# Two kernels in one launch: the first attention in steps of two heads

## The chip, the cores and the metric

One core of a Trainium2 chip runs the whole program once. The metric is the device time in microseconds of one launch, the median of several runs, and less is better. Everything is float32. The core's engines are named as the trace names them: PE is TensorE (PEld its weight loads), DVE is VectorE, ACT is ScalarE, POOL is GpSimd, SP the engine that starts most transfers.

## The reference, cut to what matters

The program computes two blocks behind each other on 512 tokens of width 1024: a differential attention with a mixture of experts behind it, and then a second mixer with a Fourier part and a neighbourhood attention. The change touches the first attention alone:

```
def diff_attention(x, w_in, q_gain, k_gain, lq1, lk1, lq2, lk2, subln, w_out, lambda_init):
    H, dh = DA_HEADS, DA_HEAD_DIM                      # 8, 64
    q, k, v = jnp.split(x @ w_in, [2 * H * dh, 4 * H * dh], axis=-1)
    q = rmsnorm(q.reshape(B, T, H, 2, dh), q_gain) * (dh ** -0.5)
    k = rmsnorm(k.reshape(B, T, H, 2, dh), k_gain)
    v = v.reshape(B, T, H, 2 * dh)
    for s in range(0, T, QBLOCK):                      # 4 tiles of 128 rows
        e = s + QBLOCK
        sc = jnp.einsum('bqhcd,bkhcd->bhcqk', q[:, s:e], k[:, :e])
        sc = jnp.where(dist >= 0, sc - slopes[:, None, None, None] * dist, -jnp.inf)
        p = jax.nn.softmax(sc, axis=-1)
        pd = p[:, :, 0] - lam * p[:, :, 1]
        outs.append(jnp.einsum('bhqk,bkhe->bqhe', pd, v[:, :e]))
    o = rmsnorm(jnp.concatenate(outs, axis=1), subln) * (1.0 - lambda_init)
    return o.reshape(B, T, H * 2 * dh) @ w_out
```

Each head has two score matrices (c = 0 and 1) over 64 dimensions, and the values are multiplied once, by the difference of the two softmaxes.

## The kernel before, in words

The program is written out by hand: each engine has one list of instructions, and semaphores tie the lists together. In the first attention all engines walk the same table, `attention_steps(s)`, which names the pieces of work of step s in order; each engine does its share of a piece where the table names it, so the table is the order of PE, DVE and ACT at once. There are 32 head pieces m = 8 t + h: row tile t (0 to 3) and head h (0 to 7). A row tile t sees 128 (t + 1) keys; this is called the width below, 128, 256, 384 or 512. The pieces of one m:

- `scores`: PE multiplies q and k into one buffer of two PSUM banks, `sc` (L983): one matmul for c = 0 on rows 0 to 63 of the array and one for c = 1 on rows 64 to 127, so the array is used as two tiles of 64 rows, marked 64*128 in the trace. All other matmuls of the stage use the full 128 rows. A float32 matmul is two instructions in the trace, a transpose one. DVE then adds the distances and takes the minimum, which is the negated maximum of the scores, from PSUM to `s_buf` (L1994, one instruction for each c), and frees the buffer. ACT takes the exponentials and their sums (L1490, one for each c).
- `pd`: DVE forms two reciprocals and a ratio (L2000 to L2002) and then the difference of the two halves (L2006).
- `pdT`: PE transposes it in t + 1 blocks (L842) into a bank `tp`, ACT copies it to `pT` (L1496).
- `pv`: PE multiplies by the values (L1000), t + 1 blocks, into a quarter of a bank `mm`; four heads fill one bank, called an o unit here. The pv waits for ACT's copy, and the first of four also claims the bank.

Beside these stand pieces that fill PE: the last six column units of the value projection, in pieces of two matmuls (`v`, L969, four instructions) while s < 16, and from s = 16 on the output projection of a row tile (`w_out`, L1021, also in pieces of two matmuls, 8 tiles of four pieces). When an o unit is full, DVE scales it into `o_sb` (`o_raw0`, `o_raw1` and, once, `o_first`, all L2016) and so frees its bank. After both units of a row tile, ACT squares (L1500), DVE takes means and POOL a power, DVE scales (`o_norm`, L2027), PE transposes the 8 heads (`oT0`, `oT1`, L842) and ACT copies them (L1507). DVE adds a full w_out unit to x (`x_add0`, `x_add1`, L2034).

There are two `sc` buffers, two `tp` banks and two `mm` banks. Each kind is used in strict turns: piece number n waits until number n - 2 is free.

```
def claim(eng, c, n, more=0):
    if n >= 2:
        eng.wait_ge(free[c][n % 2], more + n // 2)
```

The numbers are handed out by walking the same table. The v units, the o units and the w_out units share the two `mm` banks. Before the change step s holds scores(s), pd(s - 1), pdT(s - 2), a piece of w_out and pv(s - 3). Behind step 33 only w_out pieces, the transposes of the context (`cxT`, with ACT's scaled copies L1521) and of the normalised rows (`xT2`) are left, among them the squares that ACT takes of the finished rows (`norm2_first`, L1476). Then come the router and the experts.

SP's list starts transfers behind semaphores of this stage: the weights of the first experts behind the last v units, the last scores and the last w_out units.

Of the kernel before, what the change touches and what calls it, by code (L numbers as in the profile page):

```python
# [16 lines left out]
TT = SEQ // P  # L17
# [5 lines left out]
HEADS, DH = 8, 64  # L23
# [49 lines left out]
V_STEPS = 16  # L73
# [13 lines left out]
        build(nc, ctx, A, out)  # L87


def attention_steps(s):  # L90


    todo = []
    pair, second = divmod(s, 2)
    if s == 14:
        todo.append(("oT0", 0))
    if s < V_STEPS:
        todo.append(("v", 3 * pair + second))
    if s == 14:
        todo.append(("oT1", 0))  # L100
    if s < TT * HEADS:
        todo.append(("scores", s))
    if s == 10:
        todo.append(("o_first", 0))
    if 1 <= s <= TT * HEADS:
        todo.append(("pd", s - 1))
    if 2 <= s < TT * HEADS + 2:
        todo.append(("pdT", s - 2))
    if 16 <= s < TT * HEADS + 16:
        todo.append(("w_out", s - 16))  # L110
    if 3 <= s < TT * HEADS + 3:
        todo.append(("pv", s - 3))
    if s < V_STEPS and second:
        todo.append(("v", 3 * pair + 2))
    for name, at in (("o_raw0", 6), ("o_raw1", 10), ("o_mean", 11), ("o_norm", 12), ("oT0", 14), ("oT1", 14),
                     ("x_add0", 19), ("x_add1", 23)):
        t, rest = divmod(s - at, HEADS)
        if 0 <= t < TT and rest == 0 and (name, t) not in todo:
            todo.append((name, t))
    if s == HEADS * TT + 5:  # L120
        todo.append(("ctx", 0))
    if HEADS * TT + 7 <= s < HEADS * TT + 11:
        todo.append(("cxT", s - HEADS * TT - 7))
    if s == HEADS * TT + 6:
        todo.append(("norm2_first", 0))
    if s == HEADS * TT + 8:
        todo.append(("norm2", 0))
    if HEADS * TT + 11 <= s < HEADS * TT + 15:
        todo.append(("xT2", s - HEADS * TT - 11))
    return todo  # L130


ATTENTION_STEPS = HEADS * TT + 16


def moe_steps():
# [110 lines left out]
def build(nc, ctx, A, out):  # L247
# [175 lines left out]
    def book_behind(*place):  # L423
        for j in QK_T_BEHIND.get(place, []):
            book("tp", "qkT", j)
        if place in ADA_ROWS_BEHIND:
            book("tp", "ada_rows", ADA_ROWS_BEHIND[place])
# [10 lines left out]
    for i in (16, 17):  # L438
        book_behind("unit", i)
    for s in range(ATTENTION_STEPS):  # L440
        for name, m in attention_steps(s):
            if name == "scores":
                book("sc", "scores", m)
            elif name == "v" and m % 4 == 0:
                book("mm", "proj", UNITS_FIRST + m // 4)
            elif name == "pdT":
                book("tp", "pdT", m)
            elif name == "pv" and m % 4 == 0:
                book("mm", "o", m // 4)
            elif name in ("oT0", "oT1"):  # L450
                book("tp", "oT", 2 * m + int(name[-1]))
            elif name == "w_out" and m % 4 == 0:
                book("mm", "w_out", m // 4)
            elif name == "xT2":
                book("tp", "xT2", 2 * m)
                book("tp", "xT2", 2 * m + 1)
            elif name == "cxT":
                book("tp", "cxT", m)
# [370 lines left out]
    def _(pe):  # L829
# [128 lines left out]

        for s in range(ATTENTION_STEPS):
            for name, m in attention_steps(s):  # L960
                t, h = divmod(m, HEADS)
                if name == "v":
# [421 lines left out]
    def _(act):  # L1384
# [95 lines left out]
        S.activation(lam[:, 2:4], lam[:, 0:2], ACT.Exp).then_inc(lam_exp, 1)  # L1480
        for s in range(ATTENTION_STEPS):
            for name, m in attention_steps(s):
                t, h = divmod(m, HEADS)
                if name == "v" and m % 4 == 3:
# [257 lines left out]
    def _(dve):  # L1742
# [238 lines left out]

        for s in range(ATTENTION_STEPS):
            for name, m in attention_steps(s):
# [733 lines left out]
```

## Time and profile before

| | us |
|---|---|
| median of 3 runs | 930.6 (930.52 to 930.89) |
| span of the profiled execution, first to last instruction | 927.6 |
| what lies around the span in the median run | 3.0 |
| PE busy in the span | 903.8 (97%) |
| DVE, ACT, POOL busy | 364.6, 215.0, 165.1 |
| first attention | about 149 to 311 of the span |

The page gives no time of its own for the profiled execution beside its span. Times below are microseconds from the start of the span. PE's busy time counts a matmul from its start to its modelled end, and these overlap: the distance from one start to the next is what counts for a sum.

### The profile page before, as it was taken

What the parts mean: (1) busy time and instruction counts of PE and PEld (TensorE: products, weight loads), DVE (VectorE), ACT (ScalarE), POOL (GpSimd) and SP (SyncE); (2) the same over time, 40 slices, a digit from 0 to 9 for tenths busy, and PEclk for the clock granted to TensorE, in tenths of its full rate; (3) what the DMA queues carried; (4) which work ended last, traced back from release to release, by engine and by line L of the source; (5) the groups of instructions that cost most, each with busy time, mean ns of one, the idle gap of its engine ahead of it and who ended that gap; (6) DMA issues with size and microseconds to landing.
All of it is one profiled execution on the core that took longest, in us unless ns stands there. A gap on an engine that the chain in (4) does not pass through costs nothing.

```text
span 927.6 us, 13379 instructions
## 1 busy us (share of the span) xinstructions
PE 903.8 (97%) x5548; PEld 509.0 (55%) x5548; DVE 364.6 (39%) x802; ACT 215.0 (23%) x468; POOL 165.1 (18%) x159
## 2 busy tenths in 40 slices
PE   7999999999999989999999999999999999999998
PEld 3588874445565443343343333344688888755553
DVE  1765542357664463210210210047545543444431
ACT  2211213345555200010110110123202111632310
POOL 3212220000003044130230200042202211440000
PEclk9999999999999999999999999999999999999999
DMA  9935559024010978999999999961472012600002
GB/s 330 306 109 182 182 194 398 21 91 182 1 46 0 313 187 308 401 407 428 425 420 427 423 426 427 400 205 41 120 196 91 24 45 58 216 1 1 1 12 79
DMA packets 71453, 188.47 MB, mean 203 GB/s; under 512 B 31184, under 2 KB 31840, under 8 KB 65120
## 3 DMA queue, kind: packets, MB, share of 16 engines
q1 hardware_dynamic: 62416, 162.41, 47.4%
q0 software_dynamic: 5488, 18.37, 5.4%
q10 hardware_dynamic: 3488, 6.82, 1.9%
q8 instruction: 45, 0.74, 0.3%
q14 instruction: 16, 0.13, 0.0%
HBM read 168.70 MB, written 18.89 MB: 202 GB/s over the span
## 4 chain that ended last, share of the span: by engine, by line
PE 88%; DVE 4%; DMA 2%; POOL 2%; ACT 2%; issue 2%; SPq 0%; DVEq 0%; POOLq 0%; ACTq 0%
PE psum L920 20%; PE psum L1114 18%; PE psum L1135 8%; PE psum L1021 6%; PE psum L842 6%; PE psum L1265 5%; PE psum L946 5%; PE psum L969 5%; PE psum L983 3%; PE psum L1000 2%; PE psum L1333 2%; PE psum L1048 1%; PE psum L1227 1%; PE psum L1365 1%; POOL qk_st L2505 1%
## 5 line engine op out<-in xcount | busy, mean ns | idle before, releaser
L1114 PE MATMUL psum<-ring,buf_a 128*32 128x512 f32 x1536 | 169.0, 592 | 3.5 <-issue 3.5
L1114 PEld LDWEIGHTS psum<-ring,buf_a 128*32 128x32 f32 x1536 | 60.8, 110 | 107.4 <-issue 107.1
L1135 PE MATMUL psum<-ring,buf_c 128*32 128x512 f32 x768 | 86.1, 593 | 0.4 <-issue 0.4
L2578 POOL DMA_INDIRECT buf_b<-xq_d,o_sb x48 | 51.7, 1077 | 159.6 <-DVE buf_a L2193 129.6
L2216 DVE TENSOR_TENSOR buf_c<-buf_c,psum 128x512 f32<-128x512 f32 x12 | 13.1, 1088 | 156.4 <-PE psum L1114 156.4
L2505 POOL TENSOR_TENSOR qk_st<-qk_st,half 128x8 f32<-128x8 f32 x26 | 43.6, 1678 | 158.3 <-DVE qk_st L2275 72.9
L920 PE MATMUL psum<-ring,buf_a 128*128 128x256 f32 x320 | 70.9, 380 | 0.0
L920 PE MATMUL psum<-ring,buf_b 128*128 128x256 f32 x288 | 64.8, 380 | 0.0
L920 PEld LDWEIGHTS psum<-ring,buf_a 128*128 128x128 f32 x320 | 60.1, 190 | 8.2 <-issue 0.4
L1021 PE MATMUL psum<-ring,buf_b 128*128 128x512 f32 x128 | 59.8, 594 | 0.0
L1841 DVE TENSOR_TENSOR s_buf<-s_buf,psum 128x512 f32<-128x512 f32 x52 | 35.3, 686 | 61.2 <-PE psum L920 57.8
L920 PEld LDWEIGHTS psum<-ring,buf_b 128*128 128x128 f32 x288 | 53.9, 190 | 7.5 <-issue 0.6
L1135 PEld LDWEIGHTS psum<-ring,buf_c 128*32 128x32 f32 x768 | 26.5, 110 | 54.1 <-issue 54.1
L1265 PE MATMUL psum<-ring,buf_b 128*128 128x512 f32 x112 | 49.0, 595 | 0.2 <-ACT s_buf L1721 0.2
L1490 ACT ACTIVATE s_buf<-s_buf,nmx 128x128 f32<-128x128 f32 (+3 forms) x64 | 35.4, 554 | 55.2 <-DVE nmx L1994 55.2
L946 PE MATMUL psum<-ring,buf_b 128*128 128x512 f32 x96 | 44.9, 619 | 2.4 <-DMA ring<-in_da_w_in 2.4
L1994 DVE CUSTOM_DVE_ANT_0 s_buf<-psum,g_x 128x128 f32<-128x128 f32 (+3 forms) x64 | 28.9, 488 | 44.7 <-PE psum L983 44.6
L969 PE MATMUL psum<-ring,buf_b 128*128 128x512 f32 x96 | 44.8, 597 | 1.6 <-DVE o_sb L2016 0.9
L1265 PEld LDWEIGHTS psum<-ring,buf_b 128*128 128x128 f32 x112 | 21.0, 190 | 26.6 <-issue 26.0
L842 PEld LDWEIGHTS psum<-ident,pd 128*128 128x128 f32 x184 | 21.3, 141 | 23.8 <-issue 17.0
L842 PE MATMUL psum<-ident,pd 128*128 128x128 f32 x184 | 31.2, 283 | 2.2 <-DVE pd L2282 1.6
L1816 DVE TENSOR_TENSOR ring<-ring 128x1024 f32<-128x1024 f32 x23 | 27.9, 1219 | 10.4 <-PE psum L920 10.3
(302 smaller groups left out, 1159.2 us busy)
## 6 DMA issues: line engine op xcount, KB each, us to landing
ring<-in_moe_w_gate SPq DMA_DIRECT2D x16, 2048.0 KB, 12.2
ring<-in_moe_w_up SPq DMA_DIRECT2D x16, 2048.0 KB, 15.0
ring<-in_moe_w_down SPq DMA_DIRECT2D x16, 2048.0 KB, 16.0
ring<-in_w_in SPq DMA_DIRECT2D x7, 2048.0 KB, 15.2
ring<-in_w_ada SPq DMA_DIRECT2D x6, 2048.0 KB, 9.5
ring<-in_da_w_in SPq DMA_DIRECT2D x5, 2048.0 KB, 21.3
y_d<-ring POOLq DMA_DIRECT2D x1, 5632.0 KB, 21.9
y_d<-buf_b ACTq DMA_DIRECT2D x11, 512.0 KB, 11.4
```

Of the source, the lines that this page charges most:

```text
L842: last = transpose(buf("tp", n)[:, g * P:(g + 1) * P], block_in, ident[:])
L920: last = mm(out_bank[:, a * 256:(a + 1) * 256], still, moving, start=(k == 0), stop=(k == KD // 2 - 1))
L946: last = mm(buf("mm", n), hT[:, k, t * P:(t + 1) * P], slot(W_IN + c)[:, k, :], start=(k == 0), stop=(k == KD - 1))
L969: last = mm(buf("mm", n), hT[:, k, t * P:(t + 1) * P], slot(W_IN + c)[:, k, :], start=(k == 0), stop=(k == KD - 1))
L1021: last = mm(buf("mm", n), oT[:, k, t * P:(t + 1) * P], slot(W_OUT[c])[:, k, :], start=(k == 0), stop=(k == KD - 1))
L1114: last = mm(buf("mm", n)[rows, :], x_part[:, j, k, :], slot(moe_load(q, m, r))[:, k, :], start=(k == 0), stop=(k == KD - 1))
L1135: last = mm(buf("sc", n)[rows, m, :], hidT[:, s % 3, f * P + SUB * j:f * P + SUB * (j + 1)], slot(moe_load(q, 2, r), FC)[:, f, m * CH:(m + ...
L1265: last = mm(buf("sc", n)[:, a, :], mixT[:, k, t * P:(t + 1) * P], w[:, k, :], start=(k == first), stop=(k == first + 3))
L1490: last = S.activation(sc, sc, ACT.Exp, bias=nmx[:, m % 2, c:c + 1], scale=-1.0, accum_out=den[:, m % 2, c:c + 1])
L1841: V.tensor_tensor(two(part[out]) if dst is None else dst, two(part[left]), two(bank(f, j, step)), ALU.add).then_inc(sum_done[f], 1)
L2505: G.tensor_tensor(dst, src, half[:, 0:width], ALU.pow).then_inc(signal, 1)
L2578: pool.indirect_dma_start(out=xg[:, s % 2, j * 256:(j + 1) * 256], out_offset=None, in_=xn_quarters, in_offset=bass.IndirectOffsetOnAxis(a ...
```

## The change

The table is now walked in pairs. Step i holds heads 2i and 2i + 1: both scores, both pd (on DVE behind both reductions, on ACT both exponentials stand ahead of the copies), the two transposes of the preceding pair, the filling work, and the two value products of the same preceding pair. `tail_steps` holds what was at the end of a step before, the evacuations of DVE among it; it stands behind the pv pieces while there are any.

```
-def attention_steps(s):
+def attention_steps(i):
+    first, second = 2 * i, 2 * i + 1
     todo = []
-    pair, second = divmod(s, 2)
-    if s == 14:
+    if first == 14:
         todo.append(("oT0", 0))
-    if s < V_STEPS:
-        todo.append(("v", 3 * pair + second))
-    if s == 14:
+    if first < V_STEPS:
+        todo.append(("v", 3 * i))
+    if first == 14:
         todo.append(("oT1", 0))
-    if s < TT * HEADS:
-        todo.append(("scores", s))
-    if s == 10:
+    if first < V_STEPS:
+        todo.append(("v", 3 * i + 1))
+    if first == 10:
         todo.append(("o_first", 0))
-    if 1 <= s <= TT * HEADS:
-        todo.append(("pd", s - 1))
-    if 2 <= s < TT * HEADS + 2:
-        todo.append(("pdT", s - 2))
-    if 16 <= s < TT * HEADS + 16:
-        todo.append(("w_out", s - 16))
-    if 3 <= s < TT * HEADS + 3:
-        todo.append(("pv", s - 3))
-    if s < V_STEPS and second:
-        todo.append(("v", 3 * pair + 2))
-    for name, at in (("o_raw0", 6), ("o_raw1", 10), ("o_mean", 11), ("o_norm", 12), ("oT0", 14), ("oT1", 14),
-                     ("x_add0", 19), ("x_add1", 23)):
+    for s in (first, second):
+        if s < TT * HEADS:
+            todo.append(("scores", s))
+    for s in (first, second):
+        if s < TT * HEADS:
+            todo.append(("pd", s))
+    for s in (first, second):
+        if 2 <= s < TT * HEADS + 2:
+            todo.append(("pdT", s - 2))
+    if first < V_STEPS:
+        todo.append(("v", 3 * i + 2))
+    for s in (first, second):
+        if 16 <= s < TT * HEADS + 16:
+            todo.append(("w_out", s - 16))
+        if s < TT * HEADS + 2:
+            continue
+        todo += tail_steps(s)
+    t, rest = divmod(first - 14, HEADS)
+    if 1 <= t < TT and rest == 0:
+        todo += [("oT0", t), ("oT1", t)]
+    for s in (first, second):
+        if 2 <= s < TT * HEADS + 2:
+            todo.append(("pv", s - 2))
+    for s in (first, second):
+        if s < TT * HEADS + 2:
+            todo += tail_steps(s)
+    return todo
+
+def tail_steps(s):
+    todo = []
+    for name, at in (("o_raw0", 6), ("o_raw1", 10), ("o_mean", 11), ("o_norm", 12), ("x_add0", 19), ("x_add1", 23)):
         t, rest = divmod(s - at, HEADS)
-        if 0 <= t < TT and rest == 0 and (name, t) not in todo:
+        if 0 <= t < TT and rest == 0:
             todo.append((name, t))
...
-ATTENTION_STEPS = HEADS * TT + 16
+ATTENTION_STEPS = HEADS * TT // 2 + 8
```

No instruction is added or taken away; only their order on PE, DVE and ACT changes. The lines of the changed kernel stand 22 further down (L983 is L1005 there).

PE at the first heads of row tile 2, scores of width 384, before. In these rows `buf_d,buf_c` are the scores, `ident,pd` the transposes, `ring,buf_b` the output projection and `buf_a,pT` the value products:

```order
L983 MATMUL psum<-buf_d,buf_c 128x384 x2
L842 MATMUL psum<-ident,pd 128x128 x2
L1021 MATMUL psum<-ring,buf_b 128x512 x2
L1000 MATMUL psum<-buf_a,pT 128x128 x2
L983 MATMUL psum<-buf_d,buf_c 128x384 x2
L842 MATMUL psum<-ident,pd 128x128 x2
L1021 MATMUL psum<-ring,buf_b 128x512 x2
L1000 MATMUL psum<-buf_a,pT 128x128 x2
```

And now:

```order
L1005 MATMUL psum<-buf_d,buf_c 128x384 x4
L864 MATMUL psum<-ident,pd 128x128 x4
L1043 MATMUL psum<-ring,buf_b 128x512 x4
L1022 MATMUL psum<-buf_a,pT 128x128 x4
L1005 MATMUL psum<-buf_d,buf_c 128x384 x4
L864 MATMUL psum<-ident,pd 128x128 x6
```

Two heads' scores stand behind each other, and the value products now follow the transposes of the same heads, with two pieces of the output projection between.

DVE in the step of head 18, where it evacuates the o unit of heads 12 to 15 (`o_sb<-psum,rden`); `s_buf,nmx` is the reduction of new scores, `pd<-s_buf,ratio` the end of a head's difference. Before:

```order
L1994 ISA s_buf,nmx<-psum,g_x 128x384
L1994 ISA nmx 128x1
L1994 ISA s_buf,nmx<-psum,g_x 128x384
L1994 ISA nmx 128x1
L2000 RECIPROCAL rden<-den 128x1
L2001 RECIPROCAL ratio<-den 128x1
L2002 SCALAR_TENSOR_TENSOR ratio<-den,lam,ratio 128x1
L2006 SCALAR_TENSOR_TENSOR pd<-s_buf,ratio 128x384
L2016 TENSOR_TENSOR o_sb<-psum,rden 128x512
```

Now (two more reductions stand ahead of these rows):

```order
L2016 ISA s_buf,nmx<-psum,g_x 128x384
L2016 ISA nmx 128x1
L2022 RECIPROCAL rden<-den 128x1
L2023 RECIPROCAL ratio<-den 128x1
L2024 SCALAR_TENSOR_TENSOR ratio<-den,lam,ratio 128x1
L2028 SCALAR_TENSOR_TENSOR pd<-s_buf,ratio 128x384
L2022 RECIPROCAL rden<-den 128x1
L2023 RECIPROCAL ratio<-den 128x1
L2024 SCALAR_TENSOR_TENSOR ratio<-den,lam,ratio 128x1
L2028 SCALAR_TENSOR_TENSOR pd<-s_buf,ratio 128x384
L2038 TENSOR_TENSOR o_sb<-psum,rden 128x512
```

The evacuation stood behind two reductions and one head's difference; it stands behind four reductions and the differences of both heads, and PE's next o unit begins in the same step instead of in the next.

PE near the end of the stage, `ident,o_sb` being the transposes of row tile 3 and `ident,buf_d` those of the context. Before:

```order
L1021 MATMUL psum<-ring,buf_b 128x512 x8
L842 MATMUL psum<-ident,o_sb 128x128 x8
L1021 MATMUL psum<-ring,buf_b 128x512 x2
L842 MATMUL psum<-ident,buf_d 128x128 x4
L1021 MATMUL psum<-ring,buf_b 128x512 x2
L842 MATMUL psum<-ident,buf_d 128x128 x4
```

Now:

```order
L1043 MATMUL psum<-ring,buf_b 128x512 x12
L864 MATMUL psum<-ident,buf_d 128x128 x4
L864 MATMUL psum<-ident,o_sb 128x128 x8
L1043 MATMUL psum<-ring,buf_b 128x512 x2
L864 MATMUL psum<-ident,buf_d 128x128 x4
L1043 MATMUL psum<-ring,buf_b 128x512 x2
```

One more piece of the output projection and the first context transposes stand ahead of the transposes of `o_sb` now, and only one piece of the projection, the first that needs them, stands behind.

## Rows read from the trace of the kernel before

**Rows 1.** The page: the span.

```profile
span 927.6 us, 13379 instructions
```

**Rows 2.** 149 to 311 us: busy PE, PEld, DVE, ACT, POOL, granted clock, DMA.

```profile
149.00:311.00 162.00, 160.43 (x667) 84.53 (x666) 86.92 (x301) 74.82 (x204) 12.91 (x14) 1.00 0.27 104
```

**Rows 3.** What PE waited for, 149 to 312 us: total, times, longest.

```profile
PE psum L969 <- DVE o_sb L2016: 0.9, 1, 0.9
PE psum L969 <- ACT buf_a L1402: 0.7, 1, 0.7
```

**Rows 4.** The same of its weight loads, 149 to 312 us.

```profile
PEld psum L842 <- DVE buf_c L1978: 0.4, 1, 0.4
```

**Rows 5.** PE in order of time, one step of width 512: start, us.

```profile
252.25 1.13 PE L983 MATMUL psum<-buf_d,buf_c 64*128 64x512 f32 x4
253.31 0.66 PE L842 MATMUL psum<-ident,pd 128*128 128x128 f32 x4
253.80 1.88 PE L1021 MATMUL psum<-ring,buf_b 128*128 128x512 f32 x4
255.52 1.05 PE L1000 MATMUL psum<-buf_a,pT 128*128 128x128 f32 x8
256.50 1.13 PE L983 MATMUL psum<-buf_d,buf_c 64*128 64x512 f32 x4
```

**Rows 6.** PE in order of time, where no scores are left.

```profile
279.59 1.05 PE L1000 MATMUL psum<-buf_a,pT 128*128 128x128 f32 x8
280.48 1.88 PE L1021 MATMUL psum<-ring,buf_b 128*128 128x512 f32 x4
```

**Rows 7.** VectorE, its start behind the scores of 252.25.

```profile
253.42 0.69 DVE L1994 CUSTOM_DVE_ANT_0 s_buf<-psum,g_x 128x512 f32<-128x512 f32 x1 [0.38 <-PE psum L983]
```

**Rows 8.** VectorE in order of time, width 384.

```profile
229.31 0.56 DVE L1994 CUSTOM_DVE_ANT_0 s_buf<-psum,g_x 128x384 f32<-128x384 f32 x1 [0.47 <-PE psum L983]
...
230.27 0.16 DVE L2000 RECIPROCAL rden<-den 128x1 f32<-128x1 f32 x1
...
230.78 0.62 DVE L2006 SCALAR_TENSOR_TENSOR pd<-s_buf,ratio 128x384 f32<-128x384 f32 x1
```

**Rows 9.** ScalarE in order of time, width 384.

```profile
230.39 0.62 ACT L1490 ACTIVATE s_buf<-s_buf,nmx 128x384 f32<-128x384 f32 x1 [2.02 <-DVE nmx L1994]
...
231.51 0.19 ACT L1490 ACTIVATION_READ_ACCUMULATOR s_buf<-s_buf,nmx 128x1 f32 x1
231.60 0.46 ACT L1496 COPY pT<-psum 128x384 f32<-128x384 f32 x1
```

**Rows 10.** VectorE in order of time, width 128.

```profile
164.49 0.29 DVE L1994 CUSTOM_DVE_ANT_0 s_buf<-psum,g_x 128x128 f32<-128x128 f32 x1 [3.05 <-PE psum L983]
...
164.91 0.16 DVE L2000 RECIPROCAL rden<-den 128x1 f32<-128x1 f32 x1
```

**Rows 11.** ScalarE in order of time, width 128.

```profile
165.03 0.40 ACT L1490 ACTIVATE s_buf<-s_buf,nmx 128x128 f32<-128x128 f32 x1 [3.31 <-DVE nmx L1994]
...
165.82 0.24 ACT L1496 COPY pT<-psum 128x128 f32<-128x128 f32 x1
```

**Rows 12.** Groups of VectorE by shape, 149 to 312 us: busy us, mean ns.

```profile
L2016 DVE TENSOR_TENSOR o_sb<-psum,rden 128x512 f32<-128x512 f32 x8 | 5.5, 690 | 11.8 <-PE psum L1000 8.5 <-PE psum L842 3.3
...
L2027 DVE TENSOR_TENSOR o_sb<-o_sb,o_st 128x1024 f32<-128x1024 f32 x4 | 4.9, 1221 | 1.2 <-POOL o_st L2505 1.2
...
L2006 DVE SCALAR_TENSOR_TENSOR pd<-s_buf,ratio 128x128 f32<-128x128 f32 x8 | 2.8, 352 | 0.3
```

**Rows 13.** Groups of ScalarE by shape, 149 to 312 us.

```profile
L1507 ACT ACTIVATE buf_b<-psum,sub_gain 128x512 f32<-128x512 f32 x8 | 5.2, 685 | 6.8 <-PE psum L842 6.8
...
L1521 ACT ACTIVATE buf_d<-psum,mod_sh,mod_g 128x256 f32<-128x256 f32 x8 | 4.0, 559 | 0.5 <-PE psum L842 0.5
```

**Rows 14.** PE, the first products behind a wait.

```profile
176.95 1.99 PE L969 MATMUL psum<-ring,buf_b 128*128 128x512 f32 x4 [0.68 <-ACT buf_a L1402]
```

**Rows 15.** 635 to 650 us, columns as in the second group.

```profile
635.00:650.00 15.00, 13.27 (x43) 6.39 (x42) 9.45 (x20) 5.30 (x11) 3.71 (x4) 1.00 0.01 1
```

## Prediction

> **What bounds the kernel now.** I read the span first [rows 1], then the stretch of the first attention: PE has a matmul in flight for 160.4 of its 162 us, DVE and ACT about half of it, at the full granted clock of 1.00 [rows 2]. PE waits for others there only twice, 0.9 and 0.7 us [rows 3], beside small waits of its weight loads such as 0.4 for the normalised rows [rows 4]. So the stage lasts as long as PE's instructions take. The stage behind it begins when the last output projections are added, so what the stage gains or loses should reach the end.
>
> Where PE itself loses time stands in the distances between starts. Eight value products take 280.48 - 279.59 = 0.89, 0.11 each, when full-array work follows [rows 6], but 0.98 when scores follow (255.52 to 256.50) [rows 5]: 0.09 lost. Four projections of 512 columns take 255.52 - 253.80 = 1.72, 0.43 each. The scores are two slots of 512 columns, both 64-row tiles side by side, so 0.86 would do, and they take 253.31 - 252.25 = 1.06: 0.20 lost. The four transposes behind them take 0.49 instead of 4 x 0.11: 0.05 lost. Together **0.35 us for each stay of PE in the 64-row form**, entered and left 32 times now.
>
> **The change, part by part.**
>
> *Fewer changes of form.* 16 stays go, 16 x 0.35 = **5.6 us saved**, if the second pair of score slots runs as closely as full-array work does. The trace has no two heads behind each other; bounds: 0.25 a stay (the second head still exposes a weight load of 0.10) to 0.40, so 4.0 to 6.4. I take 5.6, as each piece of it is read at the edge of a stay. The Trainium skill says that a change of tiling mode drains TensorE ("TensorEngine Tiling (Array Packing)", Key Properties) and gives the drain as about 128 cycles ("TensorE: Matmul & The Clock Gate", Part 2); an estimate by these pages is 2 x 0.053 x 16 = 1.7 us at 2.4 GHz, which would leave the total 3.9 us longer than my sum. The rows hold exposed weight loads too, so they are used.
>
> *The copy of the transposes.* pv used to come a full step behind its transposes. Now it comes in the same step, and ACT makes its copy behind the exponentials of both new heads. From the end of the first head's scores, the chain is: 0.22 to DVE's start (0.11 behind the next PE start at 253.31, and 0.10 for leaving the form) [rows 5, 7]; reduction R; 0.12 to ACT's start at 230.39 (from 229.31 + 0.96) [rows 8, 9]; twice E; copy C; 0.04 hand-over. R is 0.42 at width 128 and 0.96 at 384, E 0.79 and 1.21, C 0.24 and 0.46 [rows 8 to 11], R and E being counted from the first start to the start of what follows; between and beyond I draw a line (R 0.70, 1.23; E 1.00, 1.42; C 0.35, 0.57 at 256, 512). PE covers it with the second scores S (0.21, 0.43, 0.64, 0.85 by width), the transposes T of two heads (0.11 each and 0.16 for the form) and the filling: one v piece, 1.72, in steps 0 to 7, two w_out pieces, 3.44, from step 8.
>
> Width 128, steps 1 and 2: chain 2.62, cover 0.21 + 0.38 + 1.72 = 2.31: wait 0.31 each. Step 4 (new heads 256, transposes of 128): 3.32 against 2.53: 0.79. Steps 5 and 6: 3.43 against 2.75: 0.68 each. At 384 4.22 against 4.89, at 512 5.03 against 5.32: covered. **Sum 2.8.**
>
> *The evacuation of an o unit.* Each pv with m divisible by 4 claims the bank of the o unit before it (bank turns: v or w_out, o, v or w_out, o). That unit was filled at the end of the preceding step, and DVE empties it behind both reductions and both pd. Before, it did so a step ahead of the claim. Chain from the end of the first scores: 0.22 + R + 0.12 + 2E + 0.13 (sums read, hand-over: 231.51 + 0.19 - 231.60 and 0.03) + 0.51 of small DVE work (230.27 to 230.78) + P + 0.69 + 0.04, with P 0.35, 0.49, 0.62, 0.75 [rows 8, 9, 12]. Step 3 (width 128; DVE's own two pd, 1.72, are longer there than ACT's second exponentials): 4.13 against 2.31, wait 1.82. Step 7 (256): 4.90 against 2.75, 2.15. Step 9 (384): 5.71 against 4.89, 0.82. Step 13 (512): 6.53 against 5.32, 1.21. In steps 11 and 15 the transposes of o_sb stand just ahead of the pv; DVE may overwrite o_sb only behind them: 0.20 + 0.04 + 0.69 + 0.04 = 0.97 each. **Sum 7.9.**
>
> *The transposes of o_sb.* In step 7 they come first, but `o_norm` (1.22 [rows 12]) stands behind pd(13): 0.22 + 0.70 + 0.12 + 2.00 + 0.13 + 0.51 + 0.49 + 1.22 + 0.04 = 5.43 against 2.75 + 0.68 of copy wait + 0.10 + 0.89 of products: wait 1.0. Near the end (step 19) the first context transpose goes ahead of them, so the second one of o_sb needs the bank that ACT is to clear by two scaled copies (2 x 0.56 [rows 13]): 0.20 + 1.12 + 0.04 less the 0.44 of the first: 0.9. And the projection that needs them follows at once, where one piece stood between: 0.20 + 0.04 + 0.69 [rows 13] + 0.04: 1.0. **Sum 2.9.**
>
> *Restarts.* The first products behind a wait expose a weight load: four take 1.99, not 1.88 [rows 14]. 14 waits x 0.1 = **1.4** (bounds 0 and 1.5).
>
> *Waits that go.* The two of now fall away with their restarts, 1.8, and of the small ones [rows 4] half a us, an estimate: PE arrives later everywhere. **2.3 saved.**
>
> *What moves at no cost.* SP's loads for the experts wait for PE's last units, so they move with the stage; the context load waits for the last scores, which now have even longer before ACT squares it (the cover is some 12 us of projections). POOL's powers sit in DVE's chain of step 5 to 6 and 13 to 15, with a step to spare. The experts wait for nothing that moves otherwise.
>
> **Sum**: -5.6 + 2.8 + 7.9 + 2.9 + 1.4 - 2.3 = +7.1. Made on the profiled execution: 927.6 + 7.1 = 934.7 of span, and with the 3.0 around it **937.7 us**, against the median of 930.6.
>
> **The rivals.**
>
> *A, faster: the evacuations stay hidden.* The o units alternate with the others over two banks. If DVE and ACT finish a pair's work within the 8 us that a pair takes PE at width 512, only the three o_sb waits are left: -5.6 + 2.9 + 0.3 - 2.3 = -4.7, 925.9 us. For it: DVE is busy for 87 of 162 us only [rows 2]. Against it: what counts is not the 8 us but the part up to the pv, 2.3 to 5.3, and both chains are serial. It decides when all new waits and restarts together are under 7.9 us; mine come to 15.0.
>
> *B, no change: only the claims are hidden.* Then 7.9 and 0.6 of restarts fall away: -1.4, 929.2 us. The Trainium skill says that independent groups rotated through different PSUM banks let one's evacuation overlap the next one's matmuls ("Perfetto Trace Analysis", Matmuls). By that rule this is the outcome, as the banks do rotate. Against it: DVE's list puts the evacuation behind pd of the second head, whatever the bank.
>
> *C, the second scores save nothing*: if PE drains between two heads as well. Then 7.1 + 5.6 = 12.7, 943.3 us. For it: the trace shows no such neighbours. Against it: the two slots of one head follow without a further loss.
>
> *D, the clock falls in the new pauses.* PE would wait 1 to 2 us at a time. In 635 to 650 it pauses for 1.7 of 15 us and the granted clock stays 1.00 [rows 15]. At the lower level a 7 us step would take 14: 944.7 us.
>
> **How the numbers follow.** The forecast has 0.78, A 0.05, B 0.06, C 0.07, D 0.04. Own range of the forecast: low with 6.4 saved, no restart cost and each of 14 waits 0.1 shorter: 7.1 - 0.8 - 1.4 - 1.4 = 3.5, 934.1; high with 4.0 saved and waits 0.1 longer: 7.1 + 1.6 + 1.4 = 10.1, 940.7. It holds nearly all of 0.78; I keep 934.0 to 941.0, as all others lie further off. 0.2% is 1.9 us, about what can be told from no change. Faster: A and a little of B, 0.06. Same: the rest of B, 0.05. Slower: 0.89.
>
> **What would show it.** Right: the scores (L1005) in 16 groups of eight instructions, those of width 512 taking about 1.9 to the next start (0.85 + 1.06), and a PE wait ahead of L1022 in steps 1 to 7, 9, 11, 13 and 15, put down to ACT's pT (L1518) or DVE's o_sb (L2038), 10.7 in sum; none in steps 10, 12 and 14; two waits of 1 us near 300 us; the stage's end 7 us later and every later stage at its old length. Wrong: waits that sum to under 8 us (A, B); score rows of 2 x 1.06 (C); a granted clock under 1.00 (D); or a change in the experts' stage.

## The result, and the profile after

The changed kernel takes **937.6 us** (median of 5 runs, 935.86 to 939.23), the kernel before 930.6 beside it (929.58 to 930.89): a ratio of 1.0083, 95% interval 1.0071 to 1.0095. Run again later beside its variants it took 937.9 against 930.5, 1.0080 (1.0067 to 1.0093). Beside experiments 1 to 4 the kernel before took 936.2 to 939.9 us in 5 of its 35 runs, which lowers the ratios there: by the medians they are 1.0020, 1.0011, 0.9983 and 1.0012.

The span of the profiled execution is 935.7 against 927.6 [rows 1]. That is 8.1 more where the medians differ by 7.0. In every later run the time is the span plus 1.8, so the profiled execution of before stood at 929.4, 1.2 under its median; the 3.0 around it in the prediction was that difference as well.

Where the time went is read in one stage first. PE's first v projection of the stage opens it, the first router projection closes it. The kernel before, in order of time (start, us):

```profile
149.01 1.88 PE L969 MATMUL psum<-ring,buf_b 128*128 128x512 f32 x4
```

and by the lines of the router and the experts (min, median and max of one in ns, then the first and the last start in us):

```profile
L1058 PE MATMUL psum<-buf_a,w_rt x16: 486/486/500, 310.8 to 315.6; 128*20 128x384 f32 x16
...
L1114 PE MATMUL psum<-ring,buf_a x1536: 589/592/617, 341.4 to 582.5; 128*32 128x512 f32 x192
...
L1135 PE MATMUL psum<-ring,buf_c x768: 589/592/617, 387.3 to 604.5; 128*32 128x512 f32 x192
```

The changed kernel in the same two views:

```profile
147.99 3.60 PE L991 MATMUL psum<-ring,buf_b 128*128 128x512 f32 x8
```

```profile
L1080 PE MATMUL psum<-buf_a,w_rt x16: 486/486/500, 318.2 to 323.0; 128*20 128x384 f32 x16
...
L1136 PE MATMUL psum<-ring,buf_a x1536: 589/592/617, 348.8 to 591.1; 128*32 128x512 f32 x192
...
L1157 PE MATMUL psum<-ring,buf_c x768: 589/592/617, 394.8 to 613.1; 128*32 128x512 f32 x192
```

The first attention takes 318.2 - 148.0 = 170.2 us in place of 310.8 - 149.0 = 161.8: **8.4 more**. From its end to the experts it is 30.6 in both. The experts take 264.3 against 263.1. In the 12 profiles of this study that stage lies between 263.1 and 267.0 without regard to the edits (one kernel, that of experiment 8, showed 266.0 and 263.5 in two executions), so the 1.2 there cannot be put down to the change. Ahead of the stage the changed kernel is 1.0 earlier and behind the experts 0.5 shorter; with the 8.4 and the 1.2 that makes the 8.1 of the spans.

Inside the stage, the table of PE's waits (total, times, longest) that answers to [rows 3]:

```profile
PE psum L1022 <- DVE o_sb L2038: 6.9, 6, 1.9
PE psum L1022 <- ACT pT L1518: 1.9, 4, 0.6
PE psum L1043 <- ACT buf_b L1529: 0.9, 1, 0.9
PE psum L864 <- ACT buf_d L1543: 0.8, 1, 0.8
PE psum L864 <- DVE o_sb L2049: 0.8, 1, 0.8
```

L991 is the v piece (L969 before), L1022 the value product, L2038 DVE's evacuation of an o unit, L1518 ACT's copy of the transposes, L864 a transpose, L2049 `o_norm`. The sum is 11.3 where it was 1.6. A wait is listed from the modelled end of the matmul before, some 0.16 behind the pace of one every 0.43 (a projection of 512 columns is listed with 0.59), so the distances between starts say more. Two steps in order of time, step 7 and a pair of width 512:

```profile
208.30 1.88 PE L991 MATMUL psum<-ring,buf_b 128*128 128x512 f32 x4
212.06 1.24 PE L1022 MATMUL psum<-buf_a,pT 128*128 128x128 f32 x8 [1.88 <-DVE o_sb L2038]
213.23 2.93 PE L1005 MATMUL psum<-buf_d,buf_c 64*128 64x384 f32 x8
216.10 0.79 PE L864 MATMUL psum<-ident,pd 128*128 128x128 f32 x4
216.72 3.60 PE L1043 MATMUL psum<-ring,buf_b 128*128 128x512 f32 x8
...
221.14 1.56 PE L1005 MATMUL psum<-buf_d,buf_c 64*128 64x384 f32 x8
222.64 0.88 PE L864 MATMUL psum<-ident,pd 128*128 128x128 f32 x6
...
252.80 1.99 PE L1005 MATMUL psum<-buf_d,buf_c 64*128 64x512 f32 x8
254.72 1.09 PE L864 MATMUL psum<-ident,pd 128*128 128x128 f32 x8
255.65 3.60 PE L1043 MATMUL psum<-ring,buf_b 128*128 128x512 f32 x8
```

The v piece of step 7 should take 1.72, and the products behind it start 3.76 later: 2.04 of waiting. What PE waited for stands in the rows of DVE, and then of ACT, of the same step in order of time:

```profile
208.87 0.08 DVE L2016 DVE_READ_ACCUMULATOR2_ANT nmx<- 128x1 f32 x1
209.42 0.16 DVE L2022 RECIPROCAL rden<-den 128x1 f32<-128x1 f32 x1 [0.47 <-ACT s_buf L1512]
...
210.92 0.49 DVE L2028 SCALAR_TENSOR_TENSOR pd<-s_buf,ratio 128x256 f32<-128x256 f32 x1
211.32 0.68 DVE L2038 TENSOR_TENSOR o_sb<-psum,rden 128x512 f32<-128x512 f32 x1
```

```profile
209.79 0.49 ACT L1512 ACTIVATE s_buf<-s_buf,nmx 128x256 f32<-128x256 f32 x1
...
210.28 0.62 ACT L1518 COPY pT<-psum 128x256 f32<-128x256 f32 x2
```

DVE ends the reductions at 208.95, then stands 0.5 until ACT's first exponentials are done, makes both pd, and empties the bank last, ending at 212.00; PE starts at 212.06. ACT's copies of both heads stand behind the second head's exponentials, as forecast, and end at 210.90. The first of them is there sooner, but late as well: in experiment 5, where the claim of this step is gone, the products still start 0.8 late.

At 212.06 PE goes on, and then something shows that the sum left out. The scores of 384 columns at 213.23 take 2.87 to the next start, those at 221.14 take 1.50. The windows (duration, then busy us of PE, PEld, DVE, ACT and POOL, granted clock, DMA) say why:

```profile
213.20:216.20 3.00, 3.00 (x10) 1.29 (x10) 1.04 (x4) 0.19 (x1) 0.00 (x0) 0.50 1.01 431
...
220.00:318.00 98.00, 92.72 (x417) 53.56 (x415) 56.27 (x148) 44.23 (x103) 11.27 (x13) 1.00 0.15 56
```

For 3.4 us PE runs at 0.50, the 1.2 GHz level, and everything there takes twice as long: 1.4 on the scores, 0.1 on the transposes, 0.1 on the products ahead, **some 1.6 us**. Before, the clock was 1.00 all through the stage [rows 2].

### The profile page after: what moved, and what is told of

Same layout as the page of the kernel before. It is cut to its first block, busy times and chain, and to the rows that moved or that the text cites. A ratio compares the mean times of both kernels' runs of the same rounds, so it can differ in the third digit from the quotient of the medians.

```text
span 935.7 us, 13379 instructions
## 1 busy us (share of the span) xinstructions
PE 903.0 (97%) x5548; PEld 517.3 (55%) x5548; DVE 365.8 (39%) x802; ACT 213.1 (23%) x468; POOL 164.8 (18%) x159
## 4 chain that ended last, share of the span: by engine, by line
PE 82%; DVE 6%; DMA 4%; ACT 4%; issue 2%; POOL 2%; SPq 0%; DVEq 0%; ACTq 0%; POOLq 0%
PE psum L942 20%; PE psum L1136 16%; PE psum L1157 8%; PE psum L1287 5%; PE psum L1043 5%; PE psum L864 5%; PE psum L968 5%; PE psum L991 3%; DMA ring<-in_moe_w_up 2%; PE psum L1022 2%; PE psum L1005 2%; ACT s_buf L1512 2%; PE psum L1355 2%; PE psum L1070 1%; PE psum L1249 1%
## 5 line engine op out<-in xcount | busy, mean ns | idle before, releaser
L1136 PEld LDWEIGHTS psum<-ring,buf_a 128*32 128x32 f32 x1536 | 67.4, 110 | 101.4 <-issue 90.4
L1043 PE MATMUL psum<-ring,buf_b 128*128 128x512 f32 x128 | 58.0, 593 | 0.9 <-ACT buf_b L1529 0.9
L942 PEld LDWEIGHTS psum<-ring,buf_b 128*128 128x128 f32 x288 | 53.9, 190 | 7.5 <-issue 0.6
L1287 PE MATMUL psum<-ring,buf_b 128*128 128x512 f32 x112 | 49.0, 595 | 0.2 <-ACT s_buf L1743 0.2
L968 PE MATMUL psum<-ring,buf_b 128*128 128x512 f32 x96 | 44.2, 611 | 1.9 <-DMA ring<-in_da_w_in 1.9
L991 PE MATMUL psum<-ring,buf_b 128*128 128x512 f32 x96 | 43.9, 594 | 0.0
L1287 PEld LDWEIGHTS psum<-ring,buf_b 128*128 128x128 f32 x112 | 21.0, 190 | 26.6 <-issue 26.0
L1043 PEld LDWEIGHTS psum<-ring,buf_b 128*128 128x128 f32 x128 | 22.9, 190 | 23.1 <-issue 23.1
L2527 POOL TENSOR_TENSOR o_st<-o_st,half 128x8 f32<-128x8 f32 x4 | 6.6, 1641 | 142.1 <-DVE o_st L2045 142.1
## 6 DMA issues: line engine op xcount, KB each, us to landing
y_d<-buf_b ACTq DMA_DIRECT2D x11, 512.0 KB, 11.3
```

What stands on the lines that cost most here:

```text
L942: last = mm(out_bank[:, a * 256:(a + 1) * 256], still, moving, start=(k == 0), stop=(k == KD // 2 - 1))
L968: last = mm(buf("mm", n), hT[:, k, t * P:(t + 1) * P], slot(W_IN + c)[:, k, :], start=(k == 0), stop=(k == KD - 1))
L991: last = mm(buf("mm", n), hT[:, k, t * P:(t + 1) * P], slot(W_IN + c)[:, k, :], start=(k == 0), stop=(k == KD - 1))
L1043: last = mm(buf("mm", n), oT[:, k, t * P:(t + 1) * P], slot(W_OUT[c])[:, k, :], start=(k == 0), stop=(k == KD - 1))
L1136: last = mm(buf("mm", n)[rows, :], x_part[:, j, k, :], slot(moe_load(q, m, r))[:, k, :], start=(k == 0), stop=(k == KD - 1))
L1287: last = mm(buf("sc", n)[:, a, :], mixT[:, k, t * P:(t + 1) * P], w[:, k, :], start=(k == first), stop=(k == first + 3))
```

## The experiments

All change the table of steps alone. "The stage" is from the first v projection to the first router projection.

**1. Four evacuations ahead of the new scores.**

```
+EARLY = [("o_raw0", 0), ("o_raw0", 1), ("o_raw1", 1), ("o_raw1", 2)]
...
+    early = []
+    for s in (first, second):
+        early += [entry for entry in tail_steps(s) if entry in EARLY]
...
+    todo += early
     for s in (first, second):
         if s < TT * HEADS:
             todo.append(("scores", s))
...
-            todo += tail_steps(s)
+            todo += [entry for entry in tail_steps(s) if entry not in EARLY]
```

> The changed kernel, with the evacuations of four o units (o_raw0 of row tiles 0 and 1, o_raw1 of row tiles 1 and 2) listed ahead of the new scores of their step, so that DVE empties the bank before the reductions and both pd. Theory of the claims: the value products of steps 3, 7, 9 and 13 wait 1.82, 2.15, 0.82 and 1.21 us (6.0 in sum) for these evacuations. Of it about 1.0 comes back, as the copy of the transposes ends next in steps 3 and 7 (0.31 and 0.68). So -5.0; and the stretch of 3.4 us at the lower granted clock behind the wait of step 7 (about 1.5 us) should go with the wait: -6.5, 931 us, with a granted clock of 1.000. Rival: the wait is made by the copy of the transposes or by something else that stands beside the evacuation, and moving the evacuation changes under 1 us: 937. Rival on the clock: the fall has nothing to do with the length of the wait and stays: -5.0, 932.5, and 0.998.

Measured: 932.0 us (12 runs; before 930.2; ratio 1.0004, 0.9980 to 1.0027), 1.0 above the expected figure. The waits of its value products:

```profile
PE psum L1029 <- ACT pT L1525: 2.8, 6, 0.6
PE psum L1029 <- DVE o_sb L2045: 1.6, 2, 0.8
```

DVE's share falls from 6.9 in six waits to 1.6 in two (steps 11 and 15, whose evacuations were left); the copy's rises from 1.9 to 2.8, as in steps 3 and 7 it now ends last. The stage is 311.7 - 148.0 = 163.7, 6.5 shorter, just as expected. The clock inside the stage is 1.00. The lower clock turned up elsewhere in this execution, at the experts' start, behind the gap there:

```profile
343.00:346.30 3.30, 3.30 (x20) 1.09 (x16) 0.00 (x0) 0.00 (x0) 2.69 (x3) 0.50 0.98 418
```

So the claims are shown to be the main cost, and what they cost is settled by where the evacuation stands in DVE's list.

**2. All three v pieces between transposes and products.** They cover the chains, and nothing stands ahead of the scores.

```
-    if first < V_STEPS:
-        todo.append(("v", 3 * i))
...
-    if first < V_STEPS:
-        todo.append(("v", 3 * i + 1))
...
     if first < V_STEPS:
-        todo.append(("v", 3 * i + 2))
+        todo += [("v", 3 * i), ("v", 3 * i + 1), ("v", 3 * i + 2)]
```

> The changed kernel, with all three v pieces of a step (steps 0 to 7) between the transposes and the value products, none ahead of the scores. PE then covers the chains of a step with 5.16 us of projections in place of 1.72. Theory: all waits of the value products of steps 1 to 7 go (copy 2 x 0.31 + 0.79 + 2 x 0.68 = 2.8, claims 1.82 + 2.15, the o_sb transposes' 1.0, 0.1 of restart for each of 8): -8.5, and the lower clock's 1.5 with them, less up to 2 us where three v pieces behind each other have only two banks: 928 to 930 us. Rival: PE loses the time elsewhere in the 64-row work and not in these waits (second scores, transposes): then no more than 2 us change, 935 to 938.

Measured: 931.2 us (ratio 0.9994, 0.9968 to 1.0021), 1 to 3 above what was expected, and well under what the rival said.

```profile
PE psum L1018 <- DVE o_sb L2034: 3.5, 4, 1.2
PE psum L987 <- ACT buf_a L1420: 1.4, 2, 0.7
PE psum L1001 <- ACT buf_d L1441: 0.9, 1, 0.9
```

No wait for the copy is left, and of DVE's the four of steps 9 to 15. Against the changed kernel, new are 1.4 of v units that queue for their two banks (expected as "up to 2") and 0.9 at the stage's start, where the first scores wait for ACT (L1441), which a v piece covered before. That one had not been thought of.

**3. The scores in pairs alone**, in the kernel before; the value products stay a step behind their transposes.

```
-    if s < TT * HEADS:
-        todo.append(("scores", s))
+    if s < TT * HEADS and s % 2 == 0:
+        if s > 0:
+            todo.append(("pd", s - 1))
+        todo += [("scores", s), ("scores", s + 1)]
...
-    if 1 <= s <= TT * HEADS:
+    if 1 <= s <= TT * HEADS and (s % 2 or s == TT * HEADS):
         todo.append(("pd", s - 1))
```

> The kernel before, with one part of the change alone: an even step holds the scores of its own head and of the next one, all else stays single, and the value products stay a step behind their transposes. As the 64-row transposes stand directly behind scores only in even steps, but 16 of the stays of PE in the form of the scores go, theory: -5.6 (16 x 0.35) from the fewer stays, and small new waits, as both exponentials now come at once: 3 to 5 us in sum. 926 to 929 us, under the kernel before. Rival C (the second scores save nothing): 933 to 936. Rival: what costs is having both heads' exponentials at once, not the nearer value products: then this kernel is as slow as the changed one, 937.

Measured: 928.6 us against 930.2 (ratio 0.9978, 0.9951 to 1.0006), inside the expected range, though the interval reaches no change. The stage is 307.9 - 147.7 = 160.2, 1.6 under that of before: of the 5.6 a part is lost again in waits, 3.1 us in seven where the kernel before lists 1.6 in two. Both rivals fall: it is not as slow as the changed kernel, so pairing the exponentials is not by itself what costs. What is left is the rest of the change, the value products and their claims a step nearer; experiments 2 and 4 give them time again.

**4. The value products a pair later.**

```
+        if 4 <= s < TT * HEADS + 4:
+            todo.append(("pv", s - 4))
+    for s in (first, second):
         if 2 <= s < TT * HEADS + 2:
             todo.append(("pdT", s - 2))
...
-        if 2 <= s < TT * HEADS + 2:
-            todo.append(("pv", s - 2))
```

(`o_first` moves to the end of its step.)

> The changed kernel, with the value products a pair of heads later (two steps behind their scores), ahead of the transposes, which they no longer follow in the same step; what reads o units moves with them. Copies and claims then have about a step of 8 us to end in. Theory: the copy waits (2.8) and most claims go; left are the chain over DVE's evacuation and normalising into the transposes of o_sb in step 7 (about 2) and two or three claims of about 1: 930 us (929 to 932), near the kernel before. Rival: value products directly behind scores cost a further change of weights, or the longer life of the buffers makes new waits: 934 or more.

Measured: 931.3 us (ratio 0.9997, 0.9974 to 1.0019), stage 310.4 - 148.9 = 161.4. The longest waits in its table:

```profile
PE psum L864 <- DVE o_sb L2049: 1.5, 1, 1.5
PE psum L991 <- DVE o_sb L2038: 1.0, 1, 1.0
```

No wait for a copy of the transposes is left ahead of a value product; what remains are the o_sb transposes of step 7, single claims and the two at the end.

**5. One evacuation alone**, that of step 7: as 1, with `EARLY = [("o_raw0", 1)]`.

> The changed kernel, with one evacuation alone (o_raw0 of row tile 1) listed ahead of the new scores of step 7, the step with the longest wait (1.9 us in the table of waits). Theory of the clock: in the changed kernel's profile the granted clock falls right behind this wait, for 3.4 us, which costs about 1.5 us; with the wait cut to the copy's 0.7 the first attention shows no lower clock, and the stage (first v projection to first router projection, 170.2 us) gets shorter by 1.5 for the wait and by 1.5 for the clock: 167.2; 934.6 us. Rival: the fall comes from other waits too or from the stage as a whole, and shows up at another of them: 168.7 in the stage, 936.1 us.

Measured: 935.9 us (ratio 1.0059, 1.0046 to 1.0072), stage 316.3 - 149.0 = 167.3, against 167.2 expected. Where the clock was 0.50 in the changed kernel it reads

```profile
213.20:216.20 3.00, 3.00 (x16) 1.53 (x13) 2.00 (x8) 1.31 (x5) 0.00 (x0) 1.00 0.94 399
```

and the products of step 7 start 211.79 - 209.31 - 1.72 = 0.76 late, in place of 2.04:

```profile
211.79 1.13 PE L1029 MATMUL psum<-buf_a,pT 128*128 128x128 f32 x8 [0.59 <-ACT pT L1525]
```

The stage is 2.9 shorter: 1.3 of it by the wait, and the 1.6 of the clock. The total came out 1.3 above the expected 934.6, with the experts' stage at 264.4, much as in the changed kernel.

**6. The last two transposes of o_sb earlier.**

```
+        if s == first == 38:
+            todo += [("oT0", 3), ("oT1", 3)]
...
-    if 1 <= t < TT and rest == 0:
+    if 1 <= t < TT - 1 and rest == 0:
```

> The changed kernel, with the two transposes of o_sb of the last row tile put back to where one projection piece and more stands between them and the context's transposes. Theory of the third term: the two waits of 0.8 near 300 us and the one of 0.9 ahead of the projection go with one restart each or so: -1.9 (1.5 if the projection behind still has to wait for its copy): 935.8 us, stage 168.3. Rival: the waits there belong to the context's chain, which ends last anyway, and only move behind it: 937.6.

Measured: 936.4 us (ratio 1.0075, 1.0055 to 1.0094), stage 314.9 - 148.5 = 166.5. The waits of 0.9 and 0.8 near 300 us are gone from the table. The stage is 3.7 shorter, not 1.9; nearly all of the difference is the clock (1.6). The median stands 0.6 above the expected 935.8. The wait of step 7 is the same as ever here, and no lower clock follows:

```profile
212.54 1.16 PE L1024 MATMUL psum<-buf_a,pT 128*128 128x128 f32 x8 [1.89 <-DVE o_sb L2040]
213.63 1.56 PE L1007 MATMUL psum<-buf_d,buf_c 64*128 64x384 f32 x8
215.12 0.66 PE L866 MATMUL psum<-ident,pd 128*128 128x128 f32 x4
```

1.49 to the next start, in place of 2.87.

**7. The changed kernel again.**

> The changed kernel once more, beside its own variants on this chip: 937.6 (7 above the kernel before), the longest wait in step 7, and behind it the stretch at the lower clock, if that belongs to the wait and not to chance; if it is chance, the stretch lies elsewhere or is missing, and the stage is 168.7 us in place of 170.2.

Measured: 937.9 us, the same table of waits, a stage of 318.8 - 148.6 = 170.2, and the lower clock behind step 7 once more. It was also there at the experts' start:

```profile
214.30:217.70 3.40, 3.40 (x13) 1.69 (x10) 2.39 (x11) 1.67 (x5) 0.00 (x0) 0.50 1.03 443
...
351.00:354.00 3.00, 3.00 (x20) 0.91 (x16) 0.00 (x0) 0.00 (x0) 2.39 (x3) 0.50 1.01 421
```

With experiment 6: three profiled executions hold the 1.9 us wait, and two show the fall behind it. Inside the stage the fall stands behind this wait alone, but the wait does not always bring it. The start of the experts' stage says the same: PE stands there for 1.9 to 2.6 us in all 12 profiles, and in four of them (2.0, 2.2, 2.3 and 2.6) 3.4 us at the lower clock follow. The kernel before has 1.9 there, and experiment 9 has 2.4, both without a fall:

```profile
341.44 6.28 PE L1114 MATMUL psum<-ring,buf_a 128*32 128x512 f32 x54 [1.91 <-issue]
```

```profile
340.84 7.30 PE L1139 MATMUL psum<-ring,buf_a 128*32 128x512 f32 x55 [2.39 <-issue]
```

No pause of 1.2 to 1.7 us in the 12 profiles was followed by one. What decides between the cases stays open. The DMA engines are busy in the stretches of all six falls (share 0.95 to 1.03), but so they are behind the 1.9 of experiment 6 and the 2.4 of experiment 9 (0.97 and 0.98), where the clock stays at 1.00. With the DMA engines idle the longest pause in the profiles is 1.64, so no run shows what a longer one does there.

Nor do the total times resolve it. Of the ten runs of the changed kernel, eight show a mean clock of 0.998 or less and two 1.000, and those two took 937.8 and 937.9. Of experiment 5's five runs none is under 0.999, which speaks for the wait of step 7; but experiment 4, with no wait over 1.5 us in the stage, shows 0.998 in nine of twelve.

**8. Paired scores, the waits designed away**: experiments 4 and 6 together, and

```
-    if first == 14:
-        todo.append(("oT0", 0))
...
-    if first == 14:
-        todo.append(("oT1", 0))
...
+    if first == 6:
+        todo.append(("o_raw0", 0))
...
-    if 1 <= t < TT and rest == 0:
+    if 0 <= t < TT - 1 and rest == 0:
...
-            todo += tail_steps(s)
+            todo += [entry for entry in tail_steps(s) if entry != ("o_raw0", 0)]
```

> The changed kernel with the scores still in pairs, but the waits designed away: value products two steps behind their scores and ahead of the transposes, o_raw0 of row tile 0 emptied ahead of the scores, transposes of o_sb of row tile 0 behind the v piece of their step, those of the last row tile earlier. If the 16 stays are worth 5.6 and only two claims of about 1 and a small one of the last transposes stay (2.3 + restarts), the stage is about 155 to 157 us against 161.8 before: 924 to 927 us, faster than the kernel before by 0.4 to 0.6%. Rival: the lost pauses come back elsewhere (a chain over both heads' exponentials that is over in no placement): 929 or more.

> The kernel e8_both_cured once more, beside e9 on the same chip: 0.993 of the kernel before, some 924.5, with a stage of 152.8 from the first scores to the first router projection. In its first profile the experts' stage took 266.0 us, with 3.4 us at the lower clock at its start, against 263.1 in the kernel before: if that was the clock and chance it is 263 to 265 here; if the experts' stage gives part of the gain back because it waits for its weights, it is 266 again.

Measured: **924.7 us, 0.9933 of the kernel before (0.9920 to 0.9946)**, and again 925.1, 0.9945 (0.9928 to 0.9962). The stage took 156.3 in both profiles, 5.5 less than before. The experts' stage took 266.0 and 263.5, so the 266.0 is not the kernel's, and nothing of the gain is given back there. PE's waits in the stage, from the first of the two profiles:

```profile
PE psum L1022 <- DVE o_sb L2038: 0.8, 1, 0.8
...
PE psum L991 <- ACT buf_a L1424: 0.7, 1, 0.7
```

**9. The stays put back.** In experiment 8's kernel, a piece of full-array work stands between the two heads' scores.

```
-    for s in (first, second):
-        if s < TT * HEADS:
-            todo.append(("scores", s))
+    if first < TT * HEADS:
+        todo.append(("scores", first))
+    if first < V_STEPS:
+        todo.append(("v", 3 * i + 1))
+    elif first < TT * HEADS:
+        todo.append(("pv", first - 4))
+    if first < TT * HEADS:
+        todo.append(("scores", second))
```

(Each moved piece is taken out of its old place.)

> The kernel e8_both_cured, which has hardly a wait left, with the 16 stays put back: one piece of full-array work between the two heads' scores of each pair (a v piece in steps 0 to 7, the value product of the first head in steps 8 to 15), all else as there. If a stay costs 0.35 us in and out, the stage from the first scores to the first router projection is 5.6 longer than in e8 (152.8, less 0.6 of a wait of the v pieces that this order shortens): 157.4 to 158.4, and the time 929.5 to 930.5. Rival C (the second scores save nothing): 152 to 153, 924.7. By the rows of one pair: 1.06 to the next start for each head's scores of width 512, in place of 1.9 for both.

Measured: 929.9 us, 4.8 above experiment 8 beside it (the kernel before at 930.0; ratio 0.9995, 0.9986 to 1.0004). From the first scores the stage is 160.0, above the expected range: that figure forgot that a v piece of 1.7 now lies behind the first scores and no longer ahead. From the first v projection it is 309.7 - 147.9 = 161.8 against 156.3: **5.5 for 16 stays**, though one v wait (0.7 listed, 0.9 by the starts) is gone as well. The profiled execution took 932.2, the longest of its 11; what it has over the median stands in the experts' stage (267.0). A pair of width 512 in experiment 8's second profile, and then here:

```profile
257.28 1.99 PE L1005 MATMUL psum<-buf_d,buf_c 64*128 64x512 f32 x8
259.20 2.05 PE L1022 MATMUL psum<-buf_a,pT 128*128 128x128 f32 x16
261.09 1.04 PE L864 MATMUL psum<-ident,pd 128*128 128x128 f32 x8
```

```profile
253.35 1.13 PE L1008 MATMUL psum<-buf_d,buf_c 64*128 64x512 f32 x4
254.41 1.16 PE L1025 MATMUL psum<-buf_a,pT 128*128 128x128 f32 x8
255.50 1.13 PE L1008 MATMUL psum<-buf_d,buf_c 64*128 64x512 f32 x4
256.56 1.16 PE L1025 MATMUL psum<-buf_a,pT 128*128 128x128 f32 x8
257.56 1.04 PE L867 MATMUL psum<-ident,pd 128*128 128x128 f32 x8
```

The same matmuls take 3.81 and 4.21: 0.40 for the stay.

## Why the prediction came out as it did

The forecast was 937.7, the median is 937.6. The terms of its sum held nearly to size, and one step, the clock, missed. Each against the rows:

- **Form**, 16 x 0.35. In the changed kernel a pair of width 512 takes 1.92 for scores (2 x 1.06 before), 0.93 for the transposes (2 x 0.49) and 1.88 for the products (270.53 - 268.65; 2 x 0.98): 0.20 + 0.05 + 0.08 = 0.33. Rival C is out: the two heads follow as closely as the two slots of one. Experiment 9 gives 5.5 to 6.4 for 16 (with the v wait; 16 x 0.40), from what was taken up to its upper bound. The Trainium skill's drain of about 128 cycles ("TensorE: Matmul & The Clock Gate", Part 2) gave an estimate of 1.7; the runs show three times that or more at the edges of a stay. No run tells the drain from the exposed weight loads.
- **Copy**, 2.8 forecast. The products start late by 0.39, 0.29, 0.78, 0.76 and 0.67 in steps 1, 2, 4, 5 and 6 (distance of the starts less 1.72): 2.9.
- **None where none was forecast**: in steps 10, 12 and 14 the products follow without a wait.
- **Claims**, 7.9 forecast. Steps 3, 7, 9, 13, 11 and 15: 1.65, 2.04, 0.95, 1.32, 0.94 and 0.94, in sum 7.8. Experiment 1 takes four of them away, and the stage follows. Rival B falls with it, and rival A, since DVE comes to the evacuations behind both heads' work. The banks rotate as the Trainium skill asks ("Perfetto Trace Analysis", Matmuls), and in these six claims PE waited for the evacuation all the same.
- **Transposes of o_sb**, 2.9 forecast: the listed 0.8, 0.8 and 0.9 are 0.9, 1.0 and 1.1 by the starts, 3.0 in sum. Experiment 6 removes the last two.
- **Restarts**, 0.1 each: four products behind a wait take 0.55 in place of 0.44 (175.89 to 176.44), twelve 1.51 in place of 1.43. Held.
- **Waits that go**, 2.3: the two of [rows 3] are no longer in the table. The half for small ones was not told apart.
- **The clock**: here a step missed. The sum had no clock in it. Rival D had a whole step at the lower level, 7 us, with a chance of 0.04; what came was 3.4 us at that level, 1.6 in price, in both profiles of the changed kernel. By the prediction's own list a granted clock under 1.00 was a sign of being wrong. [rows 15] spoke against a fall; their 1.7 us are in the main one pause of 1.64 (below), while the sum itself forecast a wait of 2.15 in step 7. A nearer row of the same trace, the 1.91 at 341.44 (experiment 7), has no fall either and would have spoken against D as well.

```profile
645.81 0.66 PE L842 MATMUL psum<-ident,pd 128*128 128x128 f32 x4 [1.64 <-DVE pd L2282]
```

By the profiles, the stage grew by 8.4 and the forecast was 7.1; 1.6 of clock more than makes the difference. Added up with the sizes read here the terms give -5.3 + 2.9 + 7.8 + 3.0 + 1.4 - 2.3 + 1.6 = 9.1, so 0.7 stays unassigned; the estimate for the small waits is the term that nothing tested. Where no lower clock fell, the sum fits closely: experiment 5 stands 5.5 above the stage before (7.1 - 1.5 = 5.6), experiment 1 1.9 above (7.1 - 5.0 = 2.1), experiment 6 4.7 (7.1 - 1.9 = 5.2). That the median of the total came within 0.1 us is partly luck. The profiles differ by 8.1, one more than the sum; the medians differ by 7.0, as the profiled execution of before lay 1.2 under its median and that of after 0.1. And the two runs of the changed kernel at a mean clock of 1.000 were no shorter than the others, so the 1.6 is shown in the stage and not in the total.

## What to carry to other kernels

When two items are grouped to save changes on one engine, the work of both piles up in the in-order lists of the others. Check, for each wait that the first engine has later in the same group, what now stands ahead of the releaser; a bank that rotates is free only once its evacuation's turn comes. The saving here was real (5.5 us), and was kept once the value products stood two steps behind their scores, one evacuation ahead of the new work, and the transposes of `o_sb` away from what they wait for; how much each of these gives there was not run apart.

## What had not been expected

- A pause of TensorE of 1.9 us, the longest of the stage, was followed by 3.4 us at a granted clock of 0.50 in two of three profiles, at a price of 1.6 us on top of its length. Over the 12 profiles, pauses of 1.9 to 2.6 us were followed by such a fall in 6 of 15 cases, those of 1.2 to 1.7 us in none. What decides between them is open.
- A stay in the 64-row form of these float32 matmuls cost 0.33 to 0.40 us, and two heads behind each other paid it once.
